# Tails of the key and first query projections run under later work, and the merge and its loads in another order

## The diff under test

Key tiles: the plan takes one step of the key chain for each value tile where it took three, and the tail (the last `zrstd`, `zscale`, `ztrans`) runs between later tiles; the tail of the prompt's keys runs between the first query tiles, and that of the first query projection between the first eight attention steps. The banks of the preloaded key tiles are held until `zfront` is planned.

Merge: `first_merge` takes a0, a1, r0, r1 and then the branches. The next merge step (group 0, blocks 1 and 2) loads its four weights ahead, does both `a` gates, and then `r`, `ba`, `br` for each block in turn. The reads of `oa` and `or` are issued block by block: `oa` and `or` of block 1 first, those of block 2 behind them.

Output projection: the read of `mT` for block 0 was a load of 14 chunks after `ba` of the last group and one of 2 chunks after the last store of that block; now it is one load of 16 chunks after that store. It lies in another buffer, that of block 1 is two buffers, and those are read after the last store of the merge. The extra weight slots 9 to 13 are all loaded once `ba` of the last group has ended (13 waited for the end of all merge stores, 10 for the end of the output projection); slot 14 is gone.

```diff
...
@@ -218,6 +218,7 @@
                 kuse[t] = P.bank(t, 1, 1)
+                P.held.add(t)
             P.add("pmm", kpair, t, kuse[t], 2 * c, 2)
@@ -251,6 +252,8 @@
                         rated = True
+                if step < 16:
+                    yield 0.216 * step
                 P.held.discard(u.b)
@@ -267,9 +270,12 @@
             P.add("zfront", i, t, u, role)
+            if t < pre:
+                P.held.discard(u.b)
             if t % 2 == 1:
                 ready = (i - 1, t - 1)
-            yield 0.216 * step
+            if step == 16:
+                yield 0.216 * step
             if t in mods and len(modq):
@@ -294,11 +300,8 @@
 
-    kdone = False
     for t in range(8):
-        for _ in range(3):
-            if not kdone and next(kg, "done") == "done":
-                kdone = True
+        next(kg)
         v_tile(t)
@@ -315,24 +318,26 @@
                 P.add("modulate_p", k)
-    for _ in kg:
-        pass
-    P.q0first = P.nload[2]
     q0pair = P.pair("w_in", win_idx(0), 2)
     P.add("cache", P.slot_reader[5])
+    next(kg)
     kg2 = proj_gen(kpair, range(8, 12), "k", ALLB, step=16)
     for t in range(8, 12):
+        v_tile(t)
+        next(kg, None)
         next(kg2, None)
-        v_tile(t)
-    for _ in kg2:
-        pass
+    next(kg2)
     P.ckuse = {}
-    q0 = proj_gen(q0pair, range(NT), 0, ALLB, step=16)
-    for n_, _ in enumerate(q0):
-        if n_ in (8, 10, 12, 14):
-            c = (n_ - 8) // 2
+    q0banks = list(ALLB)
+    q0 = proj_gen(q0pair, range(NT), 0, q0banks, step=16)
+    for n_ in range(12):
+        next(q0)
+        next(kg2, None)
+        if n_ in (5, 7, 9, 11):
+            c = (n_ - 5) // 2
             P.ckuse[c] = P.pool(ALLB)
             P.add("cktrans", c, P.ckuse[c])
+    q0banks[:] = [5, 6, 7]
     qpairs = [None, P.pair("w_in", win_idx(512), 0), None, None]
...
@@ -458,11 +463,17 @@
     attn = attn_gen()
+    for _ in range(4):
+        for _ in range(2):
+            next(attn)
+        next(q0, None)
+    for _ in q0:
+        pass
     for g in range(4):
...
             ft = 12 * 3.46 + 6 * 0.45 + 7 * 0.8 + 3.2
-            n = 96 if g == 0 else 104
+            n = 88 if g == 0 else 104
             weave(itertools.islice(attn, n), n, fill, ft)
@@ -672,7 +683,7 @@
     def first_merge():
-        for kind, cg in (("a", 0), ("r", 0), ("ba", 0), ("a", 1), ("r", 1), ("ba", 1), ("a", 2), ("br", 0), ("br", 1)):
+        for kind, cg in (("a", 0), ("a", 1), ("r", 0), ("r", 1), ("ba", 0), ("ba", 1), ("a", 2), ("br", 0), ("br", 1)):
             ld = mload(kind, cg)
@@ -684,6 +695,16 @@
         blocks = (1, 2) if cg < 2 else (0, 1, 2)
+        if cg == 0:
+            la, lr, lb, lq = (mload(kind, 0) for kind in ("a", "r", "ba", "br"))
+            for nb in blocks:
+                for _ in gate("a", 0, nb, la):
+                    pass
+            for nb in blocks:
+                for part in (gate("r", 0, nb, lr), branch("ba", 0, nb, lb), branch("br", 0, nb, lq)):
+                    for _ in part:
+                        pass
+            return
         la, lb = mload("a", cg), mload("ba", cg)
@@ -693,7 +714,6 @@
         if cg == 7:
-            P.add("load_mT", 0)
             P.add("load_bcg", 0, None)
@@ -703,11 +723,12 @@
                 if nb == 0:
-                    P.add("load_mT", 1)
-                elif nb == 1:
-                    P.add("load_mT", 2)
+                    P.add("load_mT", 0)
                 for t in {1: (0, 1), 2: (2, 3)}.get(nb, ()):
                     P.add("x_in", t)
+                if nb == 2:
+                    P.add("load_mT", 1)
+                    P.add("load_mT", 2)
 
@@ -777,9 +798,9 @@
     P.c_tb = ntb[0]
-    wo = [P.pair("w_out", 0), P.pair("w_out", 2, 11)]
-    for i, s_ in ((4, 9), (6, 13)):
-        wo.append([P.load("w_out", i, s_), P.load("w_out", i + 1)])
+    wo = [P.pair("w_out", 0), P.pair("w_out", 2, 11), [P.load("w_out", 4, 9), P.load("w_out", 5, 13)],
+          [P.load("w_out", 6, 10), P.load("w_out", 7)]]
+    spare = P.wlist[P.wrot]
     tl = iter(())
@@ -807,7 +828,7 @@
             for kind in ("w_g", "w_u"):
-                ld = P.load(kind, ti, 14 if (b, ti, kind) == (0, 0, "w_g") else None)
+                ld = P.load(kind, ti)
                 for e in range(2):
@@ -857,7 +878,7 @@
 
-    P.wlist = [wo[0][0].s, wo[0][1].s, 9, wo[2][1].s, wo[3][1].s, 10]
+    P.wlist = [spare, wo[0][0].s, wo[0][1].s, 9, 10, wo[3][1].s]
     P.wrot = 0
@@ -1158,8 +1179,8 @@
             slot_full(ws[k // 8])
-            pe.wait_ge(S.mT_in[(0 if k < 14 else 1) if t < 4 else 1 + t // 4], 16)
-            ins = mm(pbk[u.b][:], lhsT=T.mT[t // 4][:, k, (t % 4) * 128:(t % 4 + 1) * 128], rhs=wv(ws[k // 8], 8, 512)[:, k % 8, :], start=k == 0, stop=k == 15)
+            pe.wait_ge(S.mT_in[(0, 1 + k // 8, 3)[t // 4]], 16)
+            ins = mm(pbk[u.b][:], lhsT=T.mT[t // 4][k // 8][:, k % 8, (t % 4) * 128:(t % 4 + 1) * 128], rhs=wv(ws[k // 8], 8, 512)[:, k % 8, :], start=k == 0, stop=k == 15)
             if last and k == 7:
@@ -1373,9 +1394,12 @@
             dst = T.ga(cg, nb)[:, e, :]
-            if nb == 0 and cg in (1, 2):
-                prior = P.ba[cg - 1, 0, e]
-                act.wait_ge(S.vdone[prior.b], prior.vdone)
+            if (cg, nb) == (0, 0):
+                act.wait_ge(S.full[P.head[6, 5].b], P.head[6, 5].full)
+            elif (cg, nb) == (1, 0):
+                act.wait_ge(S.grow, 16)
+            elif (cg, nb) == (2, 0):
+                act.wait_ge(S.vdone[P.qr[7, 2].b], P.qr[7, 2].vdone)
             elif nb > 0 and cg == 0:
@@ -1387,8 +1411,8 @@
                 act.wait_ge(S.vdone[prior.b], prior.vdone)
-        if (cg, nb) == (0, 0):
-            act.wait_ge(S.vdone[P.qr[7, 2].b], P.qr[7, 2].vdone)
+            if (cg, nb) == (0, 0):
+                act.wait_ge(S.vdone[P.qr[7, 2].b], P.qr[7, 2].vdone)
         A(dst, pbk[u.b][:], AF.Tanh, scale=0.5).then_inc(S.adone[u.b], 1)
@@ -1761,9 +1785,7 @@
         dve.wait_ge(S.adone[gu.b], gu.adone)
-        if (cg, nb) == (1, 0):
-            dve.wait_ge(S.grow, 16)
-        STT(T.ta(cg, nb)[:, e, :], T.ga(cg, nb)[:, e, :], 1.0, pbk[u.b][:], ALU.add, ALU.mult).then_inc(S.vdone[u.b], 1)
+        STT(T.ga(cg, nb)[:, e, :], T.ga(cg, nb)[:, e, :], 1.0, pbk[u.b][:], ALU.add, ALU.mult).then_inc(S.vdone[u.b], 1)
 
@@ -1777,7 +1799,7 @@
             dve.wait_ge(S.mT_out[st % 2], 16 * (st // 2))
-        TT(T.mS[st % 2][:, e, :], T.ta(cg, nb)[:, e, :], T.tB[j % 2][:], ALU.add).then_inc(S.tb, 1)
+        TT(T.mS[st % 2][:, e, :], T.ga(cg, nb)[:, e, :], T.tB[j % 2][:], ALU.add).then_inc(S.tb, 1)
 
@@ -1885,16 +1907,8 @@
             pool.wait_ge(S.xn, 12)
-        elif ld.s in (9, 11, 12):
+        elif ld.s in (9, 10, 11, 12, 13):
             u = P.ba[7, 2, 1]
-            pool.wait_ge(S.full[u.b], u.full)
-        elif ld.s in (13, 14):
-            pool.wait_ge(S.tb, P.c_tb)
-            if ld.s == 13:
-                for i in range(2):
-                    pool.wait_ge(S.mT_out[i], 16 * ((P.merge_stores + 1 - i) // 2))
-        elif ld.s == 10:
-            u = P.op_last[11]
             pool.wait_ge(S.full[u.b], u.full)
@@ -1993,18 +2007,25 @@
             sp.wait_ge(S.st_out[s], 128)
-        for nb, i in ((1, 0), (1, 1), (2, 0)):
-            from_scratch(T.oaB[nb][i][:], T.oas_d, 8 * i, 8, nb, S.oa_in[2 * nb + i])
+        load_oa(1, 0)
+        load_oa(1, 1)
         for i in range(2):
             sp.wait_ge(S.or_out[i], 64)
-        for nb in (1, 2):
-            for i in range(2):
-                from_scratch(T.orB[nb][:, 8 * i:8 * i + 8, :], T.ors_d, 8 * i, 8, nb, S.or_in[2 * nb - 2 + i])
+        load_or(1)
+
+    def load_oa(nb, i):
+        from_scratch(T.oaB[nb][i][:], T.oas_d, 8 * i, 8, nb, S.oa_in[2 * nb + i])
+
+    def load_or(nb):
+        for i in range(2):
+            from_scratch(T.orB[nb][:, 8 * i:8 * i + 8, :], T.ors_d, 8 * i, 8, nb, S.or_in[2 * nb - 2 + i])
 
     def load_last():
+        load_oa(2, 0)
         u = P.br[1, 0, 1]
         sp.wait_ge(S.vdone[u.b], u.vdone)
-        from_scratch(T.oaB[2][1][:], T.oas_d, 8, 8, 2, S.oa_in[5])
+        load_oa(2, 1)
+        load_or(2)
 
@@ -2015,18 +2036,21 @@
     def load_mT(i):
-        nb = max(i - 1, 0)
+        nb = (0, 1, 1, 2)[i]
         if i == 0:
-            u = P.ba[7, 2, 1]
+            u = P.br[7, 0, 1]
+            sp.wait_ge(S.full[u.b], u.full)
         elif i == 3:
             u = P.op_last[3]
+            sp.wait_ge(S.full[u.b], u.full)
         else:
-            u = P.br[7, 0, 1]
-        sp.wait_ge(S.full[u.b], u.full)
-        k0, nk = ((0, 14), (14, 2), (0, 16), (0, 16))[i]
+            sp.wait_ge(S.tb, P.c_tb)
+            stored(7, 2)
+        k0, nk = ((0, 16), (0, 8), (8, 8), (0, 16))[i]
         for cg in range(k0 // 2, (k0 + nk) // 2):
             stored(cg, nb)
-        from_scratch(T.mT[nb][:, k0:k0 + nk, :], T.mts_d, k0, nk, nb, S.mT_in[i])
```

(22 more changed lines are left out.)

## The program it belongs to

```python
z = h @ w_in                      # q, k, v of attention | q, k, v, gate of retention | gate_a, gate_r
q_a, k_a = rms_norm(q_a), rms_norm(k_a)           # per head; latent tokens get a rotary too
o_a = block_attention(q_a, k_all, v_all)
o_r = norm(bidir_retention(q_r, k_r, v_r)) * silu(g_r)
merged = sigmoid(gate_a) * (o_a @ w_ba) + sigmoid(gate_r) * (o_r @ w_br)
x = x + g_a * (merged @ w_out)
x = x + g_f * swiglu(rms_norm(x) * (1 + sc_f) + sh_f)
```

## Where the time went without the edit

| | |
|---|---|
| time before, median of 3 runs | 3728.34 us (3654.25, 3728.34, 4199.44) |
| the profiled execution's own time | 3654.11 us |
| its span, slowest core (5) | 3653.0 us; the cores lie between 3637.4 and 3653.0 us |
| granted TensorE clock, mean of the cores | 0.977 to 0.980 |
| PE busy | 3358.6 us, 92% |
| VectorE, ScalarE busy | 1091.4 us (30%), 719.3 us (20%) |
| PE's share of the chain that ended last | 82%; DMA 11% |
| L1140 (branches of the merge), L1162 (output projection) in that chain | 8%, 4% |

### One profiled run, no edit

One profiled execution on the slowest core, in us unless ns is written; L12 is line 12 of the kernel. 1 busy time (PEld: TensorE's weight loads), 2 busy tenths in 40 slices (PEclk: granted clock), 3 DMA queues, 4 the chain that ended last, 5 costly groups with the idle time before them and its releaser, 6 DMA issues.

```text
span 3653.0 us, 51907 instructions; the slowest of 8 cores (3637.4 to 3653.0 us)
## 1 busy us (share of the span) xinstructions
PE 3358.6 (92%) x19697; PEld 1717.9 (47%) x19697; DVE 1091.4 (30%) x2727; ACT 719.3 (20%) x1454; POOL 182.2 (5%) x346
## 2 busy tenths in 40 slices
PE   2598888889999997799999899999999999999998
PEld 2244555664666553344444344444444444444443
DVE  1355445225566664111111255111121011211004
ACT  3133455642222220000000022110000000000001
POOL 0000000000000000000000000000000000000000
PEclk9898999999999999899999999999999999999999
DMA  9862554244632237533332856999889999999986
GB/s 202 159 108 51 95 96 82 62 86 75 128 71 62 50 79 157 132 69 61 68 62 57 189 175 167 205 171 171 144 154 212 171 166 151 154 218 170 169 147 129
DMA packets 102434, 463.42 MB, mean 127 GB/s; under 512 B 11120, under 2 KB 46896, under 8 KB 52656
## 3 DMA queue, kind: packets, MB, share of 16 engines
q0 software_dynamic: 51168, 348.15, 56.5%
q1 hardware_dynamic: 51024, 111.95, 9.2%
HBM read 759.92 MB, written 48.27 MB: 221 GB/s over the span
## 4 chain that ended last, share of the span: by engine, by line
PE 82%; DMA 11%; DVE 2%; issue 2%; ACT 2%; SPq 1%; another core or an unknown queue 0%; DVEq 0%; ACTq 0%; POOL 0%; POOLq 0%
PE pbk L1183 23%; PE pbk L1046 17%; PE pbk L1205 11%; PE pbk L1140 8%; PE pbk L963 5%; PE pbk L1038 4%; PE pbk L1162 4%; DMA sb_xsl<-x 2%; PE pbk L1021 2%; PE pbk L995 2%; DMA sb_wsl<-w_mod 2%; DMA mts<-sb_mS 1%; SPq L1982 1%; DMA sb_wsl<-w_g 1%; DMA sb_wsl<-w_u 1%
## 5 line engine op out<-in xcount | busy, mean ns | idle before, releaser
L1183 PE MATMUL pbk<-sb_hT,sb_wsl 128*128 128x512 bf16 x4224 | 914.7, 379 | 4.0 <-DMA sb_wsl<-w_g 2.0
L1046 PE MATMUL pbk<-sb_hT,sb_wsl 128*128 128x512 bf16 x3072 | 689.0, 382 | 5.6 <-ACT sb_kzb L1232 2.7
L1183 PEld LDWEIGHTS pbk<-sb_hT,sb_wsl 128*128 128x128 bf16 x4224 | 413.3, 98 | 504.0 <-issue 7.6
L1046 PEld LDWEIGHTS pbk<-sb_hT,sb_wsl 128*128 128x128 bf16 x3072 | 301.4, 98 | 358.4 <-issue 17.8
L1205 PE MATMUL pbk<-sb_wsl,sb_hid 128*128 128x512 bf16 x1936 | 418.3, 379 | 0.0
L1461 DVE TENSOR_TENSOR sb_hid<-pbk,sb_su 128x512 bf16<-128x512 f32 x132 | 91.0, 691 | 779.0 <-PE pbk L1183 779.0
L963 PE MATMUL pbk<-sb_wsl,sb_hT 128*128 128x512 bf16 x1152 | 296.1, 400 | 21.1 <-ACT sb_hT L1232 10.0
L1205 PEld LDWEIGHTS pbk<-sb_wsl,sb_hid 128*128 128x128 bf16 x1936 | 189.5, 98 | 228.4
L1232 ACT ACTIVATE sb_pT<-pbk 128x512 bf16<-128x512 f32 x416 | 225.0, 603 | 112.9 <-PE pbk L995 102.8
L1232 ACT ACTIVATE sb_su<-pbk 128x512 bf16<-128x512 f32 x132 | 78.8, 597 | 790.2 <-PE pbk L1183 790.2
L1140 PE MATMUL pbk<-sb_oa,sb_wsl 128*128 128x512 bf16 x768 | 173.2, 387 | 38.5 <-DMA sb_oa<-oas 38.5
(11 more groups left out here) (153 smaller groups left out, 2308.6 us busy)
## 6 DMA issues: line engine op xcount, KB each, us to landing
sb_wsl<-w_g POOLq DMA_DIRECT2D x66, 1024.0 KB, 22.2
sb_wsl<-w_u POOLq DMA_DIRECT2D x66, 1024.0 KB, 21.5
sb_wsl<-w_d POOLq DMA_DIRECT2D x60, 1024.0 KB, 9.4
sb_wsl<-w_in POOLq DMA_DIRECT2D x57, 1024.0 KB, 9.2
sb_wsl<-w_mod POOLq DMA_DIRECT2D x48, 1024.0 KB, 10.7
sb_x<-x SPq DMA_DIRECT2D x12, 1024.0 KB, 6.0
x1s<-sb_x SPq DMA_DIRECT2D x12, 1024.0 KB, 4.6
sb_x<-x1s SPq DMA_DIRECT2D x12, 1024.0 KB, 37.7
```

The source lines that it names most:

```text
L1046: ins = mm(pbk[u.b][:], lhsT=wv(ld, 16, 256)[:, k, c0:c0 + 128], rhs=hT[:, k, b * 512:(b + 1) * 512], start=k == 0, stop=k == 15)
L1183: ins = mm(pbk[u.b][:], lhsT=wv(ld, 16, 256)[:, k, e * 128:(e + 1) * 128], rhs=hT[:, k, b * 512:(b + 1) * 512], start=k == 0, stop=k == 15)
```

## Timing with the edit

The kernel needs nearly the same time, 0.47% less.

The changed kernel takes 3636.71 us (median of 6 runs) beside 3691.3 us of the kernel before in the same number; with the executions in which a die (four of the cores) ran at a lower granted clock left out, as in all comparisons below, whose rows are of cores on an undisturbed die, the ratio is 0.9953, 95% interval 0.9938 to 0.9968. That is 0.47% of about 3652 us, 17 us (12 to 23). Forecast were 52 us and a time of 3602 us; the measured time lies above the range.

The account below looks back on a forecast made before the run. TensorE was taken to bound the kernel, so only time in which it stands could be won. Sum: 15 + 20 + 20 + 0 = 55 us off 3654, less a few for new collisions: 3602 us, range 3575 to 3630.

Parts of the forecast that it names:

- first merge: Wait on attention output, 13.35 us, and the slower group after it: four gate groups moved ahead take about 15 us off.
- second merge step: Reads of blocks 1 and 2 that queue behind each other, 25.2 us: block 1 comes first, 20 us go.
- keys and queries: Waits of 25.8 us at the transposes: tails under other work give 17 us, the clock and attention start 3 us.
- output projection: Wait for weights goes, a new wait of 15 to 20 us on the merged columns comes: gain zero.
- new collisions: Whole kernel: a few us taken off the summed gain of 55 us.
- a rest of 5 us: Reads of blocks 1 and 2: a wait of about 5 us stays, since weight loads run at the same time.
- weight loads run at the same time and slow the scratch reads: Reads of blocks 1 and 2 in the merge: the reason given for a wait of about 5 us that stays.
- a clock that sags less: Keys and queries: 3 us from the clock, against a start of attention that ScalarE limits.
- VectorE has room: Keys and queries: VectorE can take the tails laid under value tiles, query tiles or attention steps; 17 us taken.

## Afterwards

### Why the prediction was wrong

The forecast of 52 us added up four places in which TensorE stood: 15 us in the first merge (token block 0), 20 us in the second merge step (blocks 1 and 2), 20 us at keys and queries, zero at the output projection, less 3 us for new collisions. The measured 17 us are the second of these. The last came out a little below zero, and the two others, 35 us, brought nothing that shows: that is the gap between forecast and result.

**The cause of the outcome.** The gain is the new order of the second merge step: both `a` gates first, then `r`, `ba`, `br` for one block at a time, with the reads of that block issued first. With this order and these reads alone put back the kernel took 1.0007 of the time before, with them 0.9953: 20 us. In the trace of core 5 the step fell from 84.0 to 59.6 us, and the granted clock in it rose from 0.88 to 1.00, since TensorE stood for 4.1 us in place of 25.1. The prediction had this mechanism (reads that queue behind each other, now in the order in which they are wanted), a rest of 5 us and a gain of 20 us: right in all three.

**First merge: forecast 15 us, got none.** The prediction reckoned with four gate groups (16 matmuls, 3.5 us each) moved ahead of a branch that waited 13.35 us for its attention output, and took the time at which that output lands as given. This step failed. Each gate of two groups that ends frees a weight slot, and the slot's next 1 MB load shares the DMA engines with the read. With the gates ahead the loads went on while the read lasted; its transfers took 35.1 us in place of 20.5 (core 5), TensorE still waited 11.8 us, and ran the next group in 5.20 us where 3.62 is its time at the full clock. With the old order put back the ratio was 0.9946 against 0.9953: no difference. With the loads from the second on held until the read had landed, its transfers took 15.5 us, the wait was gone, and the kernel took 0.9912, 15 us less. How much of these 15 us the hold would give without the moved gates was not run. The prediction used this very mechanism for the second merge step and for the output projection ("weight loads run at the same time and slow the scratch reads") and left it out here.

**Keys and queries: forecast 20 us, got none.** The prediction laid the tails of the key and query chains under other work, saw room on VectorE, and took 17 us of waits at the transposes and 3 us of a clock that sags less. The waits at the transposes did fall, but the stretch kept its length (145.6 and 145.2 us) and its granted clock (0.92 both times). The waits of core 5 between 160 and 320 us, before:

```profile
PE pbk L973 <- DVE sb_qb L1461: 22.3, 5, 5.8
```

and after:

```profile
PE pbk L994 <- DVE sb_qb L1485: 10.8, 3, 5.9
PE pbk L984 <- DVE sb_t L1485: 8.9, 2, 8.4
```

By the trace two things took the rest; neither was changed by itself. ScalarE's timeline after the change shows the first:

```profile
175.18 0.59 ACT L1325 CAST sb_vall<-pbk 128x512 bf16<-128x512 f32 x1 [12.40 <-PE pbk L984]
```

The first value tile comes two key steps earlier in the plan, so its eviction comes ahead of the next key tiles in ScalarE's order. That tile's matmuls were waiting for their weights (to 171.6 us), and ScalarE stood 12.4 us in front of the eviction, with VectorE idle 10.7 us behind it. Before, both worked through key tiles in that time. The second: VectorE now does the norm of two prompt tiles ahead of a key tile, whose bank the next tile needs, and TensorE waits 8.4 us for it. With the whole key and query part put back, the kernel had the ratio of the changed one, 0.9953 (two runs), and the waits at the transposes in this stretch were 20.8 us again. "VectorE has room" was read from its busy share; an engine with room can still stand in its order.

The start of attention shows the same exchange. The first product of attention comes 11.2 us after the first score, where it came after 20.1 us (median of the cores). But while query tiles and attention share TensorE, the waits only change their name. Core 5, 340 to 660 us, before:

```profile
PE pbk L995 <- ACT sb_pT L1232: 17.2, 21, 1.0
PE pbk L1003 <- ACT sb_pT L1232: 4.8, 5, 1.0
...
PE pbk L963 <- DVE sb_t L1461: 3.2, 3, 2.1
```

and after:

```profile
PE pbk L984 <- DVE sb_t L1485: 16.2, 11, 3.5
PE pbk L975 <- DVE sb_ut L1485: 6.8, 3, 2.9
...
PE pbk L1016 <- ACT sb_pT L1253: 3.0, 4, 1.3
```

22 us on exponentials became 23 us on banks that VectorE had not yet read. With the key and query part put back the same rows on exponentials are there again (17.3 and 4.8 us). How these banks came to be late in detail wasn't tried.

**Output projection: forecast zero, got a small loss.** The prediction expected the wait for weights to turn into one of 15 to 20 us on the merged columns, behind the last store and beside six weight loads. The mechanism was right and the wait a little longer: 21.8 us on core 5 (19.9 to 26.3 on the eight cores), in place of 17.3 us, and the stage with its wait is 3.6 us longer on this core, 5 us on the median of the eight. With the output weights from the fifth on held until those columns had landed, the store took 10.3 in place of 18.3 us, the read 10.7 in place of 29.1 us, and the kernel 19 us less (0.9902).

**What was not in the sum.** The eviction of retention value tiles (the copy of a finished tile out of its bank) one step later shortened the last attention group from 110.8 to 103.5 us. Put back alone, it left the kernel's time as it was (0.9952): the stretch of the retention products is about 5 us shorter without it. So it explains most of the shorter attention in the trace and none of the outcome that could be resolved.

**The account.** Forecast were 15 + 20 + 20 + 0 us. By the runs and traces they are 0 + 20 + 0 and 4 to 5 us lost at the output projection, about 16 us beside the measured 17. The 15 us of the first merge and 19 us more in front of the output projection lay under weight loads: with both held back the kernel took 0.9869 of the time before, 48 us less. The 20 us of keys and queries were not found again.

On the shared engines, the Trainium skill, "DMA: Bandwidth & Descriptors", section "Queues, rings and completion order", states that each DMA engine goes round between the queues that have work for it, a packet at a time. The traces agree in kind: a transfer of the read took 15.5 us with the later weight loads held off and 35.1 us beside a chain of them. Between 1330 and 1410 us the read's queue moved about 1 KB a packet, as the profile counts packets (3.15 MB in 2,928), and that of the weight loads about 7 KB (6.68 MB in 911). How much of an engine a queue got was not measured by itself, so whether these sizes set the share stays open.

### What to carry to other kernels

A wait on a DMA doesn't end at a fixed time: work that is moved ahead of it frees buffers, and the loads that this starts share the DMA engines with the very transfer that is waited for. Look at what the queues issue while the transfer runs, and hold back the loads that are needed later than it. And before a step is moved in a program order, ask on each engine what then stands behind it: VectorE, 61% busy in the key stretch, still stood 10.7 us because the next step in its order waited for ScalarE, and ScalarE stood for a tile whose weights had not landed.

### What was not expected of the hardware

Loads that are wanted late can cost more than they save. In the first merge two weight loads that went out 13 and 5 us later let a 2 MB read of scratch land in half the time (15.5 us a transfer against 35.1), and TensorE did not wait for those weights. In front of the output projection four loads held back let a store of 256 KB land in 10.3 us where it took 18.3, and cost 9.7 us of waiting for weights (core 5). The granted clock follows such waits. Behind the 11.8 us it was 0.56 over the first eight matmuls and 1.00 over the next eight, and the sixteen took 5.20 us; behind no wait it was 1.00, and they took 3.62 us.
